# The attention's transposed probabilities leave PSUM by VectorE instead of ScalarE

**Trace summary.** One profiled execution on the slowest core, in us unless ns is written; L12 is line 12 of the kernel. 1 busy time (PEld: TensorE's weight loads), 2 busy tenths in 40 slices (PEclk: granted clock), 3 DMA queues, 4 the chain that ended last, 5 costly groups with the idle time before them and its releaser, 6 DMA issues.

```text
span 1654.0 us, 24446 instructions
## 1 busy us (share of the span) xinstructions
PE 1207.7 (73%) x8645; PEld 455.8 (28%) x8645; DVE 1100.2 (67%) x2850; ACT 538.9 (33%) x1547; POOL 635.8 (38%) x516
## 2 busy tenths in 40 slices
PE   4999889776778766667678757677787566666765
PEld 2454457211224421112244211132343111111110
DVE  3677438486566996866669968765599754555544
ACT  3021110234523233345333334363322333333332
POOL 0000000254445434544444444444543455555552
PEclk9999899987789987888989877699998776777666
DMA  9984610699999999999999999999999999999997
GB/s 338 387 285 169 219 46 30 233 422 421 380 421 420 419 403 399 420 421 368 421 421 415 398 398 420 421 342 422 420 421 392 383 421 421 421 421 422 420 421 302
DMA packets 109361, 608.89 MB, mean 368 GB/s; under 512 B 11432, under 2 KB 15736, under 8 KB 43192
## 3 DMA queue, kind: packets, MB, share of 16 engines
q0 software_dynamic: 73728, 536.90, 79.2%
q1 hardware_dynamic: 31752, 61.77, 10.3%
q10 hardware_dynamic: 3760, 8.65, 1.3%
HBM read 600.60 MB, written 6.55 MB: 367 GB/s over the span
## 4 chain that ended last, share of the span: by engine, by line
DMA 37%; PE 31%; DVE 16%; issue 8%; ACT 6%; POOL 1%; SPq 0%; DVEq 0%; ACTq 0%; POOLq 0%
DMA ring<-in_peer_uv,eidT 36%; PE A L608 7%; PE acc L817 6%; PE H L801 6%; DVE ring L1396 5%; PE B L749 2%; PE acc L778 2%; ACT lhs L1033 1%; PE A L709 1%; DMA ring<-in_ada_w 1%; POOL ring L522 1%; DVE prT L1307 1%; ACT gel L1024 1%; PE A L672 1%; PE acc L759 1%
## 5 line engine op out<-in xcount | busy, mean ns | idle before, releaser
L522 POOL DMA_INDIRECT ring<-in_peer_uv,eidT x512 | 635.6, 1241 | 997.0 <-PE acc L817 652.2
L1396 DVE SCALAR_TENSOR_TENSOR ring<-ring,hrow 128x1024 f32<-128x1024 f32 x512 | 617.2, 1223 | 348.9 <-DMA ring<-in_peer_uv,eidT 242.6
L817 PE MATMUL acc<-ring,lhs 128*32 128x256 f32 x4096 | 386.0, 460 | 391.6 <-ACT lhs L1033 383.7
L801 PE MATMUL H<-front,cst 32*32 32x512 f32 x2048 | 357.4, 776 | 6.3 <-ACT hrow L1016 1.9
L817 PEld LDWEIGHTS acc<-ring,lhs 128*32 128x32 f32 x4096 | 89.2, 118 | 808.8 <-ACT lhs L1033 729.0
L1024 ACT ACTIVATE gel<-dots 128x1 f32<-128x1 f32 x512 | 102.7, 201 | 566.8 <-DVE ring L1396 564.1
L1016 ACT ACTIVATE hrow<-H 128x512 f32<-128x512 f32 x256 | 151.7, 592 | 182.4 <-PE H L801 181.3
L1033 ACT ACTIVATE lhs<-gmask,gel 128x4 f32<-128x4 f32 x512 | 154.1, 301 | 20.5 <-PE acc L817 2.2
L749 PE MATMUL B<-tile_in,wq_sb 128*128 128x128 f32 x1024 | 133.3, 287 | 0.0
L749 PEld LDWEIGHTS B<-tile_in,wq_sb 128*128 128x128 f32 x1024 | 124.6, 199 | 18.0 <-issue 17.4
L801 PEld LDWEIGHTS H<-front,cst 32*32 32x32 f32 x2048 | 43.7, 116 | 147.4 <-issue 71.9
(11 more groups left out here) (197 smaller groups left out, 1018.5 us busy)
## 6 DMA issues: line engine op xcount, KB each, us to landing
ring<-in_ada_w SPq DMA_DIRECT2D x6, 2048.0 KB, 16.2
wq_sb<-in_ada_w SPq DMA_DIRECT2D x5, 2048.0 KB, 11.6
wq_sb<-in_peer_wq SPq DMA_DIRECT2D x4, 2048.0 KB, 16.0
ring<-in_peer_uv,eidT POOLq DMA_INDIRECT x512, 13.7
front<-in_w_in SPq DMA_DIRECT2D x2, 2048.0 KB, 14.5
ring<-in_w_in SPq DMA_DIRECT2D x2, 2048.0 KB, 15.6
shared<-in_sub_t ACTq DMA_DIRECT2D x4, 1024.0 KB, 9.4
wq_sb<-in_x SPq DMA_DIRECT2D x4, 512.0 KB, 7.7
```

What stands on the lines that cost most here:

```text
L522: pool.indirect_dma_start(uvbuf[t % NB], None, peer_uv[0], bass.IndirectOffsetOnAxis(ap=eidT[:, j % 2, at:at + 1], axis=0),).then_inc(uv_l ...
L801: last = mm(H[rows, :], ident[rows, at:at + 1].broadcast_to([32, 32]), front[rows, 1 + j % 2, half * 512:(half + 1) * 512], start=True, st ...
L817: last = mm(acc[k % 2][32 * c4:32 * c4 + 32, 0:256], lhs[:, g % 2, n % 8, :], vbuf[s % NB][:, 256 * c4:256 * c4 + 256], start=(s % 32 == 0 ...
L1396: v.scalar_tensor_tensor(out=buf, in0=buf, scalar=1.0, in1=hrow[:, n % 2, :], op0=ALU.mult, op1=ALU.mult, accum_out=dots[:, s % DB:s % DB ...
```

**Starting point.**

| | before |
|---|---|
| median of 3 runs | 1656.76 us (1650.25 to 1657.54) |
| profiled execution, its own time / span | 1655.79 / 1654.0 us |
| busy: PE / DVE / ACT / POOL | 73% / 67% / 33% / 38% of the span |
| DMA | 608.89 MB, mean 368 GB/s |
| mean granted TensorE clock | 0.847 |
| the 32 copies `prT<-T` on ACT | 0.271 / 0.434 / 0.597 us (min / median / max) |
| chain that ended last | DMA 37%, PE 31%, DVE 16%, issue 8%, ACT 6% |

**Reference program.**

```python
# sparse attention, per tile of 128 queries, 8 heads of 64, keys chosen by an indexer
logits = q . k * scale - slope * |distance|        # masked where a key isn't chosen
p      = softmax(logits)
o      = p @ v                                     # then RMSNorm, W_out, residual
# PEER feed-forward, per token 8 heads x 16 experts = 128 experts
a   = gelu(h2 . u_tab[eid])                        # one row of 1024 for each expert
out = sum over experts of gate * a * v_tab[eid]
```

**Modification.** The block with its waits and its two copies is taken from ScalarE's even pieces of the attention (e = 2, 4, 6, 8) and put into VectorE's, which had nothing at even e. The copy is `activation(Copy)` before and `tensor_copy` after; sizes, buffers and semaphores are the same.

```diff
@@ block.scalar, front_piece
                             act.wait_ge(biased, 8 * j + h + 1)
                             fn(pr[:, h % 2, 0:W], lg[:, h % 2, 0:W], ACT.Exp, bias=mn8[:, h:h + 1], scale=-1.0,
                                accum_out=rs8[:, h:h + 1]).then_inc(expd, 1)
-                    if e % 2 == 0 and 2 <= e < 10:
-                        if e == 2 and j >= 1:
-                            act.wait_ge(pscores, 4 * j)
-                        if 8 * j + e > 2:
-                            act.wait_ge(pv_done, 8 * j + e - 2)
-                        for h in (e - 2, e - 1):
-                            act.wait_ge(probT, 8 * j + h + 1)
-                            fn(prT[:, h % 2, 0:W], T[h % 2][:, 0:W], ACT.Copy).then_inc(probT_taken, 1)
@@ block.vector, front_piece
                             tell(after().tensor_tensor_reduce(
                                 out=lg[:, h % 2, 0:W], in0=bias[:, 0:W], in1=A[h % 2][:, 0:W], scale=2.0 ** -(h + 1),
                                 scalar=3e38, op0=ALU.add, op1=ALU.min, accum_out=mn8[:, h:h + 1]), biased, 8 * j + h + 1)
+                    if e % 2 == 0 and 2 <= e < 10:
+                        if e == 2 and j >= 1:
+                            dve.wait_ge(pscores, 4 * j)
+                        if 8 * j + e > 2:
+                            dve.wait_ge(pv_done, 8 * j + e - 2)
+                        for h in (e - 2, e - 1):
+                            dve.wait_ge(probT, 8 * j + h + 1)
+                            v.tensor_copy(prT[:, h % 2, 0:W], T[h % 2][:, 0:W]).then_inc(probT_taken, 1)
```

**After the run.** The kernel now needs 1.3% more time.

| | before | after |
|---|---|---|
| median of four runs | 1656.26 us (1650.25 to 1657.54) | 1677.71 us (1671.92 to 1680.98) |
| ratio to before | | 1.0133, 95% interval [1.0115, 1.0151] |
| span of the profiled execution | 1654.0 us | 1679.2 us |

The kernel is 21.45 us slower. First the page of the kernel after: line 1, and the groups of the dot products and of the moved copies (busy us, mean ns | idle time before them, and what ended it).

What follows compares the result with a forecast made beforehand. Gathers bind the expert loop, except the engine chain in tiles 1 to 3's attention. Twelve delays, 17 to 26 us, less a few, plus about 1 us outside the loop: about +17, 1673 us, 8 in 10 within 1659 to 1688.

Steps and rivals of the forecast that it cites:

- Where it acts: Attention of tiles 1 to 3 in the expert loop: bound by the chain of engines, not gathers; missing gathers paid at the end.
- the seven gather buffers: Strongest opposing case, expert loop: they and VectorE's idle time absorb the delay, leaving 1657 us; within 0.5% had chance 0.18.
- first dip: Gather slowdown round tile 1's attention before the change: 367 GB/s against 421 in a 30 us window, costing about 3.9 us.
- The copies' length: Attention's even pieces: copies take about the same time on VectorE as on ScalarE, 0.87 us for two of 384 columns.
- The delay at one place: Even attention pieces: next gelu 1.4 us late; exponentials about 2.2 us late where the following biases are two steps off.
- The count: Four pieces in each of tiles 1 to 3 make twelve places: 17 us at 1.4 us each, 26 at 2.2.
- the buffers and the last pieces: Gather buffering at a tile's start, and each tile's final piece without exponentials behind it, take a few us off.
- Tile 0: Outside the expert loop: its biases now queue behind copies, adding about 1 us.
- ScalarE's release: Attention's even pieces: freeing ScalarE of the copies is worth little; no size in us given.
- Rivals: From the follow-up experiments: VectorE's copies are longer and take its time from the loop; no chance given.

**Why the prediction was right.**

The main cause: VectorE runs its program in order, and in the even pieces of the attention it now has to stand still until TensorE has accumulated the step and transposed the probabilities, and then copy them, before it may make the next step's dot product. The kernel took 1677.7 us against 1656.3. With VectorE made to stand still in the same places until ScalarE had made the copies, the kernel took 1676.7 us: holding VectorE up through the transposes and the copies gives the whole loss, whichever engine copies. The prediction was 1673 us, within 1659 to 1688, and slower.

- **Where it acts.** The prediction said that the attention of tiles 1 to 3 is bound by the chain of engines and not by the gathers, so that delays there are paid. It held. In each tile the loop behind the attention was as late as the attention's last pair of copies: the copies 6.0, 16.3 and 26.4 us later than before, the loop 5.8, 16.5 and 27.3 us. So the seven gather buffers took up hardly any of the delay. In the profiled executions the transfer time lost round the three attentions (400 to 460, 725 to 800 and 1060 to 1140 us), against 421 GB/s, went from 16.9 to 39.1 us. Two of the prediction's readings were slightly off: its first dip comes to 3.8 us, not 3.9, and windows that take in the whole attention give 4.1, 5.2 and 7.6 us for the three.
- **The copies' length.** It said that they take about the same time on either engine. In fact a copy of 384 columns took 0.556 us on VectorE and 0.489 us on ScalarE, one of 512 columns 0.688 and 0.595 us; a pair of 384 columns took 1.10 and 1.02 us at tile 2's first two places, against 0.87 us before. The direction agrees with the Trainium skill, "VectorE: DVE Perf Modes", section "Specifications", which puts ScalarE closer to PSUM and VectorE closer to SBUF. The step was a little off, and it mattered little: holding VectorE up while ScalarE made the shorter copies cost 21.0 us, the change 21.5 us.
- **The delay at one place.** Predicted was a gelu 1.4 us late. From the start of the copies to the next gelu it took 2.27 us at tile 2's first place, against 0.76 us at the same place before, so 1.5 us more. Predicted were exponentials about 2.2 us late where two steps lie between. From the copies to the exponentials it was 4.60 against 3.18 us at the first place of tile 2 (1.4 us more), 6.21 against 3.04 us at the second (3.2 us more) and 5.19 against 3.62 us at the third (1.6 us more). At the second, two dot products and, between them and the biases, the closing of a region of the output (two operations of 0.42 us), which VectorE used to have done ahead of time, stood on the chain. The prediction did not count the closing.
- **The count.** Twelve places at 1.4 to 2.2 us were 17 to 26 us, cut to 17 by "a few" us for the buffers and the last pieces, which was not worked out. The measured loss of 21.5 us is 1.8 us for each of the twelve. For one tile the two sizes give 5.6 to 8.8 us; the attention cost 4.6, 9.0 and 9.4 us in the profiled executions, so tile 1 stayed below and tiles 2 and 3 came out above. The sum was some 4 us short. The cut was too large or the delay of a place too small; which of them isn't shown. The loop between the tiles added 3.1 us, and the loop behind them gave 2.3 us back. That 17 came so near to 21.5 us is in part luck.
- **Tile 0.** Predicted was about 1 us. Its last pair of copies started 1.8 us later than before (204.05 against 202.27), but its first bias was already 1.5 us late (194.63 against 193.14), from work ahead of the attention; 0.3 us is left.
- **ScalarE's release.** It was said to be worth little. In the change nothing of it is seen, since ScalarE then waited for the dot products instead (7.24 us idle at the first place of tile 2). With VectorE's copies moved one piece later, behind the biases, the kernel took 1649.2 us, ratio to before 0.9964, interval [0.9944, 0.9983], and ScalarE made two gelus at 742.42 and 742.85 us, before the transposes started at 744.70. So the release may be worth some us there. It isn't shown: a kernel with copies added to VectorE and nothing taken from ScalarE also came out below the kernel before, at 1651.7 us, interval [0.9971, 1.0000].
- **Rivals.** That the copies as such take VectorE's time from the loop is excluded: with 32 copies added to VectorE's even pieces that waited for no other engine (10.7 us of work) the kernel took 1651.7 us, and with the real copies one piece later 1649.2 us, neither slower than before. Their time does count where VectorE has first waited: with VectorE standing still only until the transposes were done, while ScalarE copied, the kernel took 1664.3 us, 8.5 us of the loss; the other 12.5 us came when it stood through the copies too.
- **TensorE's clock.** The granted clock, which changes between two levels (2.4 and 1.2 GHz), was lower on average in the window of tile 2's attention (0.80 against 0.88) and in tile 3's (0.82 against 0.88), where TensorE was busy for less of the time (50.81 against 54.49 us of 75, 56.53 against 58.69 us of 80); in tile 1's it was 0.80 against 0.79. By the chain that ended last it carries little of the loss: over the attention of the three tiles TensorE's matmuls on that chain fell from 48.2 to 36.8 us (the logits and transposes among them stayed, 19.4 against 19.5 us), and VectorE's dot products went from none to 20.9 us. With the copies one piece later the clock was 0.82 in tile 2's window too, and that kernel was faster than before. A part is there all the same: in tile 2, 1.5 of the 9.0 us arose ahead of VectorE's first wait, where the logits took 1.65 against 1.02 us; ahead of the first waits of tiles 1 and 3 the lag changed by +0.8 and -1.3 us.

The Trainium skill, "TensorEngine Tiling (Array Packing)", section "PSUM Bottleneck", advises using both ScalarE and VectorE to empty PSUM once tiling has made TensorE faster. Here it depends on the place: the same VectorE copies gave 1677.7 us in the even piece and 1649.2 us one piece later.

**What to carry to other kernels.**

An operation moved to an idler engine brings its wait along, and in an in-order program the wait costs whatever that engine had been doing ahead: read what the engine did during the time in which it will now stand still. Here the wait alone cost 8.5 us, and the time of the copies behind it another 12.5 us, though VectorE was idle for a third of the kernel; one piece later, behind the work that the other engines wanted next, the same copies cost nothing. So put such a copy behind that work, as late as its consumer can bear.

**What was not expected of the hardware.**

A copy of 512 float32 columns from PSUM took VectorE 0.688 us and ScalarE 0.595 us, and VectorE's copy of the same columns within SBUF 0.433 us; with 128 columns it was 0.289, 0.275 and 0.227 us. The Trainium skill, "VectorE: DVE Perf Modes", section "The TRN2 errata", gives cycle counts for such copies out of PSUM. The estimate by them for 512 columns is 0.658 us on VectorE and 0.570 us on ScalarE, with its factor Accel taken as 1. The trace is 4 to 5% above both.
